# One decoder layer: attention scores a pair sooner, gelu of u behind the last exponentials, u times mixed v on VectorE

**Profiler page.** The page is one execution under the profiler, slowest core; times in us unless marked ns, Lnnn a source line. Parts: engine busy times, 40 slices in busy tenths (PEclk is TensorE's granted clock), DMA queues, the critical chain, the costliest instruction groups (busy, mean ns, idle before and its releaser), DMA issues.

```text
span 281.4 us, 6273 instructions; the slowest of 8 cores (274.0 to 281.4 us)
## 1 busy us (share of the span) xinstructions
PE 256.7 (91%) x2434; PEld 241.6 (86%) x2434; DVE 234.4 (83%) x358; ACT 204.5 (73%) x331; POOL 62.4 (22%) x81
## 2 busy tenths in 40 slices
PE   3278999999999999799999997999999999999972
PEld 3268999899897988589999986999999999999971
DVE  1379969779997999864999969999999999989912
ACT  4468675685999999954856786767998969676600
POOL 3220080091005300012400020021442222053511
PEclk9999988999889999957988997998888899889997
DMA  6989999997878477993877673999999998999202
GB/s 174 308 293 277 327 300 290 317 334 197 294 225 307 181 240 245 294 293 103 280 264 217 230 274 97 299 321 348 335 328 319 291 336 276 293 339 358 108 0 76
DMA packets 21389, 73.07 MB, mean 260 GB/s; under 512 B 3024, under 2 KB 3408, under 8 KB 21360
## 3 DMA queue, kind: packets, MB, share of 16 engines
q1 hardware_dynamic: 21216, 72.66, 79.2%
q10 hardware_dynamic: 144, 0.02, 0.0%
HBM read 71.86 MB, written 1.06 MB: 259 GB/s over the span
## 4 chain that ended last, share of the span: by engine, by line
PE 78%; DVE 9%; issue 4%; ACT 3%; DMA 3%; POOL 1%; SPq 0%; POOLq 0%; DVEq 0%; ACTq 0%
PE ps L1202 44%; PE ps L1209 21%; DVE w_lo L582 5%; DMA raw<-weights 3%; PE ps L998 2%; PE ps L1096 2%; ACT w_hi L385 1%; PE ps L1078 1%; ACT x_cat L385 1%; PE ps L1025 1%; PE ps L1026 1%; PE ps L1029 1%; PE ps L1068 1%; PE ps L1037 1%; POOL rstd L889 1%
## 5 line engine op out<-in xcount | busy, mean ns | idle before, releaser
L582 DVE SCALAR_TENSOR_TENSOR w_lo<-raw,w_hi 128x1024 f16<-128x1024 f32 x132 | 165.9, 1279 | 6.7 <-ACT w_hi L385 6.3
L385 ACT ACTIVATE w_hi<-raw 128x1024 fp32r<-128x1024 f32 x129 | 133.5, 1050 | 21.3 <-DMA raw<-weights 20.9
L1202 PE MATMUL ps<-x_cat,w_hi 128*128 128x260 f32 x608 | 98.7, 309 | 2.7 <-DVE x_cat L630 1.5
L1202 PEld LDWEIGHTS ps<-x_cat,w_hi 128*128 128x128 f32 x608 | 84.4, 207 | 5.0 <-issue 3.2
L1209 PE MATMUL ps<-x,w_lo 128*128 128x130 f16 x608 | 52.0, 233 | 1.9 <-DVE w_lo L582 1.9
L1209 PEld LDWEIGHTS ps<-x,w_lo 128*128 128x128 f16 x608 | 37.9, 103 | 5.7 <-DVE w_lo L582 2.1
L385 ACT ACTIVATE low_sums<-ps 128x260 f32<-128x260 f32 x54 | 20.1, 373 | 30.3 <-PE ps L1209 30.3
L1202 PE MATMUL ps<-r_cat,w_hi 128*128 128x260 f32 x256 | 40.0, 301 | 0.0
L1202 PEld LDWEIGHTS ps<-r_cat,w_hi 128*128 128x128 f32 x256 | 34.1, 199 | 0.0
L919 POOL TENSOR_TENSOR r_cat<-relu,r_cat 128x260 fp32r<-128x260 f32 x16 | 15.1, 948 | 35.7 <-ACT r_cat L385 35.6
L1209 PE MATMUL ps<-r,w_lo 128*128 128x130 f16 x256 | 21.1, 227 | 0.0
(11 more groups left out here) (184 smaller groups left out, 305.9 us busy)
## 6 DMA issues: line engine op xcount, KB each, us to landing
raw<-weights SPq DMA_DIRECT2D x132, 512.0 KB, 6.6
x<-x_own SPq DMA_DIRECT2D x2, 260.0 KB, 3.3
y_out<-y SPq DMA_DIRECT2D x2, 260.0 KB, 2.1
xp<-x_prev SPq DMA_DIRECT2D x1, 512.0 KB, 11.6
mix_w<-sgu_t SPq DMA_DIRECT2D x1, 512.0 KB, 8.1
mix_b<-sgu_b SPq DMA_DIRECT2D x1, 512.0 KB, 12.1
kv_out<-kv SPq DMA_DIRECT2D x1, 260.0 KB, 6.0
kt_dec<-cache_kt SPq DMA_DIRECT2D x1, 128.0 KB, 4.8
```

The lines of the kernel that those rows point to most:

```text
L385: return nc.scalar.activation(dst, src, ACT.Copy, scale=scale)
L582: stt(out=w_lo[:, c % RING], in0=raw[:, c % RAW], scalar=W_SCALE, in1=w_hi[:, c % RING].bitcast(F32), op0=ALU.mult, op1=ALU.subtract).then ...
L1202: mm(ps[:, slot(p) + j, 0:2 * TT], w_hi[:, c % RING, i, j * P:(j + 1) * P], x_[:, k, :, :].rearrange("p a t -> p (a t)"), start=(k == 0), ...
```

**Starting point.**

| | before |
|---|---|
| time, median of 3 runs | 282.73 us (282.2 to 283.59) |
| time of the profiled execution | 283.12 us |
| its span on the slowest core | 281.4 us |
| spans of the 8 cores | 274.0 to 281.4 us |
| busy: TensorE, VectorE, ScalarE, GpSimd | 91%, 83%, 73%, 22% |
| chain that ended last: TensorE, VectorE, issue, ScalarE | 78%, 9%, 4%, 3% |

**Task.**

```python
u, v, q, k, va, ga, gb = split(rmsnorm(x) @ w_in)
u, v = gelu(u), gelu(v)
a = u * (tril(W_s[g]) @ rmsnorm(v) + b[g])            # branch A, chunks of 128 positions
b = softmax(q k^T * scale - slope * dist, sink) @ va   # branch B, window 128, 16 heads, 4 kv heads
h = sigmoid(ga) * (a @ w_oa) + sigmoid(gb) * (b @ w_ob)
x = x + h @ w_out
x = x + relu(rmsnorm(x) @ w_up)**2 @ w_down
```

**Modification.** Scores of groups 1, 2 and 3 move from pairs 13, 16 and 19 to pairs 12, 15 and 18; transposes and value products stay at pairs 14, 17, 20, 23 and 16, 19, 22, 25. What hangs on the scores moves with them: exponentials, division, and the decode row's steps (scores from pair 15 to 14, transpose from 21 to 20, values from 23 to 22). The gelu of u moves from the end of pair 14 to the end of pair 19. The product u times mixed v moves from GpSimd in pair 15 to VectorE at the end of pair 20, the high part of a_cat on ScalarE from the end of pair 16 to the start of pair 21, its low part and a_16 on VectorE from the end of pair 17 to the end of pair 21.

```diff
-SCORES = [FIRST["u"] + 3 * g for g in range(NG)]
-TURN_P = [p + 4 for p in SCORES]
+SCORES = [FIRST["u"] + n for n in (0, 2, 5, 8)]
+TURN_P = [FIRST["u"] + n for n in (4, 7, 10, 13)]
+GELU_U = SCORES[-1] + 1
...
+                if p == GELU_U + 2:
+                    act.wait_ge(a_ready, 1)
+                    copy(a_cat[:, :, 0, :], u[:, :, :], X_SCALE).then_inc(a_hi, 1)
                 if p == DEC_SCORES + 1:
...
-                if p == FIRST["ga"]:
+                if p == GELU_U:
                     act.wait_ge(added, FIRST["ga"])
                     nc.scalar.activation(u[:, :, :], u[:, :, :], ACT.Gelu_apprx_tanh).then_inc(u_gelu, 1)
-                if p == FIRST["ga"] + 2:
-                    act.wait_ge(a_ready, 1)
-                    copy(a_cat[:, :, 0, :], u[:, :, :], X_SCALE).then_inc(a_hi, 1)
...
+                if p == GELU_U + 1:
+                    dve.wait_ge(mix_s_ready, 1)
+                    dve.wait_ge(u_gelu, 1)
+                    tt(u[:, :, :], u[:, :, :], mix[:, :, :], ALU.mult).then_inc(a_ready, 1)
...
-                if p == FIRST["ga"] + 3:
+                if p == GELU_U + 2:
                     dve.wait_ge(a_hi, 1)
                     rest_of(a_cat[:, :, 1, :], u[:, :, :], a_cat[:, :, 0, :]).then_inc(a_split, 1)
                     to_16(a_16[:, :, :], a_cat[:, :, 0, :]).then_inc(a_16_ready, 1)
...
-                if p == FIRST["ga"] + 1:
-                    pool.wait_ge(mix_s_ready, 1)
-                    pool.wait_ge(u_gelu, 1)
-                    two(u[:, :, :], u[:, :, :], mix[:, :, :], ALU.mult).then_inc(a_ready, 1)
```

**Effect.** The kernel now needs 0.98% more time.

The changed kernel takes 284.07 us against 282.5 us before (medians of all 20 executions of each), 0.6% more. So taken, the ratio is 1.0098, 95% interval 1.0069 to 1.0127: about 1% slower. When the two kernels were timed again later the ratio was 1.0028 (0.9977 to 1.0078), which is not clear of 1.

A forecast was written before the change was run, and what follows sets the result against it. The prediction took TensorE as the bound where the change acts: +5.5 us for the new wait, -2.6 us for the old gap, part won back by splits, +2.5 us in sum. It forecast 285.2 us, range 279.5 to 288.5.

The forecast's parts named there:

- TensorE is the bound there, and its one gap is ScalarE's copy of attended, with low-clock work behind it: Before the transpose of group 3: TensorE stands still 2.63 us, and the next matmul group takes 2.10 us against 1.23.
- One table load is saved, and it is used up: ScalarE up to a_cat: about 1.28 us less, used up by waiting for VectorE's product of pair 20.
- GpSimd's product goes off, VectorE gets one, and neither is on the path: Product u times mixed v: off GpSimd, about 1.2 us on VectorE; neither on the path by itself.
- The low part of a_cat comes too late, TensorE waits 5 to 6 us: Pair 21: a_cat's low part done at 119 to 121; TensorE stands 5 to 6 us ahead of pair 22.
- The old gap of 2.63 us vanishes, the low clock behind it stays: Before the transpose of group 3: the 2.63 us wait vanishes behind the new one; the low clock after it stays.
- Part is won back by splits made ahead, about 0.4 us: Splits made ahead win back part of the loss, taking the sum from +2.9 us to +2.5 us.
- The other side: ScalarE catches up, the wait shrinks to about 1 us, the clock holds: Freed ScalarE catches up with TensorE, a_cat wait about 1 us, end near 278 us; faster by over 0.5%: 0.28.
- The sum, +2.5 us: Whole kernel: +5.5 us new wait, -2.6 us old gap, makes +2.9 us; with splits made ahead, +2.5 us.

**Why the prediction was right, and where it was off.**

The main cause of the loss, shown: TensorE stands 6.47 us at the start of pair 22, the first of the product a @ w_oa, for the low part of its operand a_cat, on every core, because gelu, product, high part and low part were put directly ahead of this first reader; the old wait of 2.64 us before the transpose of group 3 goes away in exchange. With the same chain moved one pair sooner and nothing else changed, the wait is 0.25 us and the kernel runs at 0.9929 (0.9896 to 0.9963) of the kernel before, while the changed kernel on the same chip is at 1.0028 (0.9977 to 1.0078). With the late chain alone, scores at their old pairs, the wait is 7.68 us.

- *TensorE is the bound there, and its one gap is ScalarE's copy of attended, with low-clock work behind it.* Right on the core it was read from; six of the eight cores had a second gap, of 1.3 us, in stage ga. On core 0 the main gap was 2.64 us and the next weight group took 2.10 us instead of 1.23.
- *One table load is saved, and it is used up.* Right. ScalarE went from 331 to 330 instructions; the reload before the decode row's exponential is gone, 1.28 us. The Trainium skill ("ScalarE: Activation LUTs", sections "Table sets: the hidden batching unit" and "What ACT_TABLE_LOAD costs") advises to batch activations by table set and puts a switch at about 2.66 us, load and drain together. The trace agrees that a load goes away when the gelu follows all exponentials, but shows only the load: the gelu starts 1.29 us after its load started (104.33 and 105.62). The measurement decides.
- *GpSimd's product goes off, VectorE gets one, and neither is on the path.* Half right. With only this product moved, from the first scores to the first matmul on a_cat every core took 51.3 to 51.4 us against 50.3: GpSimd then makes the score biases of three groups in a row, and VectorE's split beside the third takes 2.57 us instead of 1.21. In the changed kernel the same split takes 2.57 us, and TensorE stands 1.06 to 1.09 us for VectorE's sums soon after, on all eight cores. The 1.3 us gap in stage ga is gone in exchange.
- *The low part of a_cat comes too late, TensorE waits 5 to 6 us.* Right in kind, a little small: 6.47 us. But 5 to 6 us does not follow from the prediction's own times: a low part at 119 to 121, with TensorE there at 114.39 and the decode row's values (1.67 us in the changed kernel) still to do, leaves a wait of 3 to 5 us. On the core that the prediction read, the first matmul on a_cat before stands at 114.39, on core 0 at 110.44; shifted by these 3.95 us the low part was forecast to end at 115 to 117 on core 0, and it ended at 118.2. What was under-counted is the waiting in turn: VectorE stood 3.68 us for ScalarE's sums of pair 20, ScalarE 1.83 us for VectorE's product.
- *The old gap of 2.63 us vanishes, the low clock behind it stays.* The gap vanished. The low clock's cost did not stay, it shrank: this is the step that was sized wrong. From the value product of pair 22 to the start of stage ob core 0 took 22.35 us before (109.43 to 131.78) and 25.05 us after (109.32 to 134.37), which is 2.70 us more, while the waits alone grew by 3.83 us. The other 1.13 us came back because slow work stood behind the gap from 116.28 to about 124.2 before, and only from 118.37 to about 123.0 after; 0.76 of it is the decode row's values, which took 2.43 us behind the gap before and 1.67 us ahead of it after.
- *Part is won back by splits made ahead, about 0.4 us.* The traces do not show it. Stage ob took 13.2 us before (131.78 to the first matmul on h_cat at 145.0) and 11.9 us after (134.37 to 146.3) on core 0, but TensorE waits for nothing there in either, and the time goes with the granted clock: over the eight cores 12.8 to 13.5 us before, at 0.82 to 0.89, and 11.9 to 12.0 us after, at 1.00. When the changed kernel ran again, with the same wait of 6.5 us ahead of it, ob took 13.1 to 13.4 us at 0.82 to 0.87; with only the product moved to VectorE it took 11.9 to 12.0 us at 1.00. So the 1.3 us is the clock of that execution, and no win of the change.
- *The other side: ScalarE catches up, the wait shrinks to about 1 us, the clock holds.* It did not happen in this change. It is nearly what the chain one pair sooner shows: a wait of 0.25 us and a granted clock of 1.00 in pairs 22 to 25 on core 0.
- *The sum, +2.5 us.* The ratio of 1.0098 on 282.5 us is +2.8 us (1.9 to 3.6); the second measurement of the same pair of kernels gave +0.8 us (-0.7 to +2.2). On core 0 the span grew by 1.4 us, with a higher clock in ob. From the first scores to the start of ob the median core took 71.7 us before and 74.4 us after, +2.7, near the forecast of +2.9 ahead of the splits; but there the wait, 1 us longer than the 5.5 of the sum, and the low clock, which cost 1.1 us less, cancel. So the nearness of the number is in part luck, and two measurements of +2.8 and +0.8 us leave the size of the loss open.

Two parts of the change are not the main cause. VectorE's product in the old pair alone gave 1.0014 (0.9967 to 1.0061). With the chain back in pair 14, the scores sooner and the product on VectorE, core 3 took 70.0 us from the first scores to the start of ob, against 71.7 before and 74.4 after (medians of the cores). What such a kernel takes in all stays open.

Of the clock the windows of core 0 say: 0.50 from 115 to 120 us, the lower of the two levels, in the time that TensorE stood. The Trainium skill ("TensorE: Matmul & The Clock Gate", section "HAM oscillation — how this bites in real kernels") says that waits between bursts of matmuls drop the engine to half speed, so that the next burst starts slow; the trace agrees, with 2.07 us for a group that takes 1.20 us else.

**What to carry to other kernels.**

Before moving a tile's producers later to save work on one engine, look up how long ahead of its reader the tile was done, and add up the new chain with every item that stands between its links in each engine's order: here 10 us of slack were given up for one load of 1.28 us. A chain that goes back and forth between two in-order engines costs more than its parts, since each hand-over waits for all that the other engine has queued first (here 3.68, 1.83 and 1.22 us). One pair sooner was enough: try the neighbouring slots before judging such a move. And set stretches of two traces against each other only at the same granted clock: stage ob alone differed by 1.3 us that the change had no part in.

**What the runs showed of the hardware.**

A higher granted clock bought almost nothing behind the change. Windows of core 0, before and then after:

```profile
135.00:165.00 30.00, 29.07 (x282) 27.90 (x280) 26.18 (x50) 21.55 (x40) 1.56 (x2) 0.88 0.77 242
165.00:200.00 35.00, 34.21 (x337) 33.14 (x338) 33.46 (x46) 27.14 (x42) 7.09 (x7) 0.87 0.92 299
```

```profile
135.00:165.00 30.00, 28.01 (x294) 26.81 (x294) 27.10 (x49) 21.78 (x37) 2.47 (x2) 1.00 0.82 275
165.00:200.00 35.00, 32.71 (x351) 31.23 (x350) 33.62 (x48) 27.48 (x45) 7.27 (x7) 1.00 0.86 287
```

The clock is 0.88 and 0.87 before, 1.00 in both after, and yet from the first h_cat to the last r_cat matmul core 0 took 119.8 us before (145.0 to 264.8) and 119.4 after (146.3 to 265.7). VectorE is busy for 33.5 of 35 us in the second window in either; a faster TensorE only idles more there. In stage ob, where TensorE waits for nothing, the clock did count: the changed kernel took 11.9 to 12.0 us there at 1.00 and 13.1 to 13.4 us at 0.82 to 0.87.

Low-clock work came behind short gaps too, and not on every core. In the second run of the kernel with the chain one pair sooner all eight cores wait 1.94 to 1.96 us in pair 20; the next weight group took 2.08 to 2.10 us on five of them and 1.23 us on three.
